# Output stage of a hybrid encoder block: y tiles in four pieces on ScalarE's queue, residual rows with them, w_out rows one per beat

## The chip, the cores and the metric
One Trainium2 chip, 8 cores. Each core computes one of the 8 batch elements from start to end; there is no traffic between cores. The metric is device time in microseconds (us) of the slowest core. Below, PE is TensorE, DVE is VectorE, ACT is ScalarE, POOL is GpSimd and SP is SyncE; SP, ACT and POOL each issue DMAs on a queue of their own.

## The reference, cut to what matters
```python
def rmsnorm(x, g):
    y = x * rsqrt(mean(x * x, axis=-1) + EPS)
    return y * g

h = rmsnorm(x, norm_g)                      # x: (8, 4096, 1024) float32
q, k, v, z_a, lr_f, lr_b, b_gate, c_gate, h_c, z_c = split(h @ w_in)
o = gla(q, k, v, forward) + gla(q, k, v, backward)      # 4 heads, dk 128, dv 256
y_a = rmsnorm(o, gla_norm_g) * silu(z_a)                # width 1024
y_c = b_gate * conv3(c_gate * h_c) * silu(z_c)          # width 1024
x = x + concatenate([y_a, y_c]) @ w_out                 # (4096, 2048) @ (2048, 1024)
out = rmsnorm(x, final_g)
```

## The kernel before, in words
Every engine runs an order of work written out by hand, in "beats". Beats 0 to 31 normalise x and begin the convolution group. Then each head h has two passes over the 32 token tiles: pass 1 (beats `b1(h, i)`) projects v and z and runs one scan; pass 2 (beats `b2(h, i)`) runs the other scan and gives the tile's y. The convolution's matrix products fill up the beats of heads 0 to 2. What y the kernel has goes, transposed, to a scratch array in DRAM (`yT_scratch`, 16 chunks of 128 channels; chunks 0 to 5 are heads 0 to 2, 6 and 7 are head 3, 8 to 15 the convolution).

The output product is done in pass 2 of head 3, the last 250 us, together with that head's attention. Four token tiles make a group gq of 512 tokens. For each group, `yT_scratch` chunks 8 to 15 and 0 to 5 are loaded into SBUF (`hT`, two buffers, groups alternate; the buffers lie over parts of h that are dead by then). Chunks 6 and 7 of a tile are that tile's own y: DVE writes `ytok` (function `y`, L957) and SP's queue transposes it into `hT` with a DMA (`y4_tr`, L1353).

One beat of this stage, on PE: scores of tile i+1, one scan step and `o_proj` of tile i, `out_main(i)` for the first half of the 1024 output columns (14 products of 128x512, L528), `out_finish(i-1)` (the last 4 products of the tile before, which wait for its transpose, L538), `out_main(i)` for the second half. `out_main` waits at every fourth tile for the group's load (semaphore `s_y4`). On DVE: `y(i)`, `final(i-2)` (L980), `resid(i-1)` (adds the rows of x, L968). On ACT: `att_b(i+1)` (L710), `rms_o(i)` (L627 to L631), `rms_out(i-1)` (L736 to L740), which waits for `resid(i-1)`. On POOL: one cast of the state and `out_store(i-2)` (L1205), a DMA of 512 KB.

On SP, in this order in beat i: a transpose of k every fourth beat, the load of the z gate `t2i` of tile i+2 (L1330), `y4_tr(i)`, in beats with i % 4 == 1 the two loads of the next group (L1362 of 1024 KB, L1363 of 768 KB), then `x4_load(i+2)` (L1370, 512 KB), which waits for `resid(i-1)`. Group 0 is loaded from ACT's queue in beat 25 of pass 1 of head 3 (L781, L782), group 1 and the row `final_g` (`fg`) from SP's in beat 0 of pass 2.

The weight w_out goes into `hT` too: rows 8 to 15 (chunks of 128 rows, 256 KB in SBUF) straight from DRAM on POOL's queue, four at a time in beats 3 and 7 of pass 1 of head 3 (L1264), rows 0 to 7 through `wst` with a scale on POOL (L1200).

Of the kernel before, what the change touches and what calls it, by code (L numbers as in the profile page):

```python
# [6 lines left out]
F32 = mybir.dt.float32  # L7
# [124 lines left out]
def build():  # L132
# [17 lines left out]
    with ExitStack() as st:  # L150
        def sb(name, shape, dt, stack=st):
            return stack.enter_context(nc.sbuf_tensor(name, shape, dt))

        def sem(name):
            return st.enter_context(nc.semaphore(name))
# [23 lines left out]
        def yt_c(gq, c0, c1):  # L179
            o = (2 - 2 * (gq % 2)) * KC * 512  # L180
            return hT[:, o + c0 * 512:o + c1 * 512].rearrange("p (c s) -> p c s", c=c1 - c0)
# [48 lines left out]
        with ExitStack() as pw:  # L230
# [2 lines left out]
            whk = sb("whk_sb", [128, KC, 128], BF16, pw)  # L233
            whvz = sb("whvz_sb", [128, KC, 512], BF16, pw)

        x4 = [sb("x4_%d" % i, [128, D], F32) for i in range(3)]
        r4 = [sb("r4_%d" % i, [128, D], F32) for i in range(3)]
        fg = sb("fg", [128, D], F32)


        with ExitStack() as p1:
# [54 lines left out]
        s_wo, s_wst = [sem("wo%d_loaded" % i) for i in range(8)], [sem("wst%d_loaded" % i) for i in range(2)]  # L296
        s_wsc = sem("wo_scaled")
        s_fg = sem("fg_loaded")
        s_y4 = [sem("yt_loaded%d" % i) for i in range(2)]
        s_yq = [sem("y%d_transposed" % i) for i in range(2)]  # L300
        s_x4 = [sem("x4_loaded%d" % i) for i in range(3)]
# [7 lines left out]
        with nc.Block() as block:  # L309
            @block.tensor  # L310
            def _(e):
# [200 lines left out]

                def out_main(t, halves=(0, 1)):
                    if t % 4 == 0:
                        e.wait_ge(s_y4[(t // 4) % 2], 32 * (t // 8 + 1))
                    for half in halves:
                        bank = 2 * (t % 2) + half
                        if t >= 2:
                            e.wait_ge(s_r, 2 * (t - 2) + half + 1)
                        else:  # L520
                            e.wait_ge((s_ef1, s_eb1, s_qb, s_kb)[bank], NG * NH)
                        for c in (8, 9, 10, 11, 12, 13, 14, 15, 0, 1, 2, 3, 4, 5):
                            if t == 0 and half == 0:
                                if c >= 8:
                                    e.wait_ge(s_wo[c - 8], 16)
                                else:
                                    e.wait_ge(s_wsc, 8)
                            ins = e.matmul(pb[bank][:, :], lhsT=yt_c(t // 4, c, c + 1)[:, 0, (t % 4) * 128:(t % 4 + 1) * 128],  # L528
                                           rhs=wo_t(c)[:, half * 512:(half + 1) * 512], start=(c == 8), stop=False)
                    if half == 1:  # L530
                        ins.then_inc(s_main, 1)
# [88 lines left out]
            def _(e):  # L620
# [98 lines left out]
                def rms_out(t):  # L719
# [19 lines left out]
                    e.wait_ge(s_ln4, t + 1)  # L739
                    e.activation(out=rstd, in_=lnv, func=AF.Exp, scale=-0.5).then_inc(s_rstd4, 1)  # L740

                out_junk = conv_rest[:, 0:512].bitcast(BF16)
                e.wait_ge(s_pad, 1)
                e.activation(out=stat4[:, 0:1], in_=stat4[:, 1:2], func=AF.Exp).then_inc(s_tab, 1)
# [18 lines left out]
                for h in range(NH):  # L763
                    for i in range(NT):
                        G, jj = divmod(i, 4)
                        if jj == 0 and G < NG - 1:
                            decays_f(h, G + 1)
                        vz(h, i)
                        if jj == 0 and G < NG - 1:
                            decays_b(h, G + 1)  # L770
                            growths(h, G + 1)
                        if jj == 3 and G < NG - 2:
                            gates(h, G + 2, 6, 1)
                        if i % 2 == 1:
                            z_pair(16 * h + i // 2)
                        if h == 3 and i == 25:
                            for k in range(2):
                                e.wait_ge(s_yst[k], 16 * 24)
                                e.wait_ge(s_ycst[k], 16 * NU // 2)
                            e.wait_ge(s_vz, 3 * NT + 24)  # L780
                            e.dma_start(out=yt_c(0, 8, 16), in_=yT_v[:, 8:16, 0:512]).then_inc(s_y4[0], 16)  # L781
                            e.dma_start(out=yt_c(0, 0, 6), in_=yT_v[:, 0:6, 0:512]).then_inc(s_y4[0], 16)  # L782
                        for u, p in PARTS[b1(h, i)]:
                            conv(u, p)
                    att_b(h, 0)
                    for i in range(NT):
                        if i + 1 < NT:
                            att_b(h, i + 1)
                        if h == 3:
                            rms_o(h, i)  # L790
                            if i:
                                rms_out(i - 1)
                            continue
                        rms_o(h, i)
                        if i == 25:
# [288 lines left out]
            def _(e):  # L1084
# [118 lines left out]
                def out_store(t):  # L1203
                    e.wait_ge(s_fin, t + 1)
                    e.dma_start(out=out_d[t * 128:(t + 1) * 128, :], in_=r4[t % 3][:]).then_inc(s_out[t % 3], 16)  # L1205

                e.memset(stat4[:], 0.0).then_inc(s_pad, 1)
                load_conv_part(0, Z)
                e.memset(ident[:], 0.0).then_inc(s_pad, 1)
# [36 lines left out]
                for h in range(NH):  # L1246
                    for i in range(NT):
# [9 lines left out]
                            t2z(16 * h + i // 2)  # L1257
                        for u, p in late(i, b, 2):
                            yc_out(u, p)
                        if h == 3 and jj == 3 and G < 2:  # L1260

                            e.wait_ge(s_vz, 3 * NT + 4 * (G + 1))
                            for c in range(12 - 4 * G, 16 - 4 * G):
                                e.dma_start(out=wo_t(c), in_=wo_d[c]).then_inc(s_wo[c - 8], 16)  # L1264
                        if h == 3 and 12 <= i < 24 and (i - 12) % 3 < 2:
                            wo_scale((i - 12) // 3 * 2 + (i - 12) % 3)
                    for i in range(NT):
# [20 lines left out]
            def _(e):  # L1288
# [64 lines left out]
                    e.dma_start_transpose(out=yt_c(t // 4, 6, 8)[:, :, (t % 4) * 128:(t % 4 + 1) * 128],  # L1353
                                          in_=ytok[(t // 2) % 2][:].rearrange("p j n t -> p (j n t)")[:, (t % 2) * 256:(t % 2) * 256 + 256]).then_inc(s_yq[t % 2], 16)

                def yt_load(gq):
                    if gq == 1:
                        e.wait_ge(s_vz, 4 * NT)
                    else:
                        e.wait_ge(s_main, 4 * (gq - 1))  # L1360
                    tok = slice(gq * 512, (gq + 1) * 512)
                    e.dma_start(out=yt_c(gq, 8, 16), in_=yT_v[:, 8:16, tok]).then_inc(s_y4[gq % 2], 16)  # L1362
                    e.dma_start(out=yt_c(gq, 0, 6), in_=yT_v[:, 0:6, tok]).then_inc(s_y4[gq % 2], 16)  # L1363

                def x4_load(t):
                    if t == 0:
                        e.wait_ge(s_pc[B], NU)
                    if t >= 3:
                        e.wait_ge(s_r, 2 * (t - 2))
                    e.dma_start(out=x4[t % 3][:], in_=x_d[t * 128:(t + 1) * 128, :]).then_inc(s_x4[t % 3], 16)  # L1370

                def wst_load(j):
# [19 lines left out]
                for h in range(NH):  # L1392
                    for i in range(NT):
# [9 lines left out]
                        if i == 30:  # L1403
                            k2_tr(h, 0)
                            k2_tr(h, 1)
                        if h == 3 and i >= 29:
                            x4_load(i - 29)
                    for i in range(4, 7):
                        t2_load(h, i)
                    for i in range(NT):  # L1410
# [10 lines left out]
                            yc_store(u, p)  # L1421
                        if h == 3:
                            y4_tr(i)
                        if h == 3 and i == 0:
                            yt_load(1)
                            e.dma_start(out=fg[:], in_=fg_d.partition_broadcast(128)).then_inc(s_fg, 16)
                        if h == 3 and i % 4 == 1 and 1 < i < 28:
                            yt_load(i // 4 + 1)
                        if h == 3 and 1 <= i < NT - 2:
                            x4_load(i + 2)  # L1430
                    if h < 3:
                        y_out(h, NT // 2 - 1)
                        y_store(h, NT // 2 - 1)
# [43 lines left out]
```

## Time and profile before

| | |
|---|---|
| time, 3 runs | median 1186.15 us (1181.73 to 1187.71) |
| the profiled execution's own time | 1187.18 us |
| span of its slowest core (core 1) | 1185.6 us; the 8 cores 1170.7 to 1185.6 |
| PE busy | 1136.1 us (96%) |
| DVE, ACT, POOL busy | 738.0, 696.0, 460.0 us |
| DMA | 147.90 MB, mean 125 GB/s |
| landing of a load of 1024 KB / 768 KB of y, median | 7.3 / 12.3 us |

All times in rows are us from the start of that core's span unless marked ns. "PE pb L538 <- DMA hT<-ytok" reads: PE, at line 538, waited for a DMA that writes `hT` from `ytok`. Names are without their buffer numbers; `x4` shows as x and `r4` as r. PEclk is the share of TensorE's full clock that was granted. A DMA's landing time counts from its issue. The core shown is core 1 unless a line says otherwise.

### The profile page before, as it was taken

The numbers are of one execution on the slowest core, as the hardware profiler recorded it, in microseconds if no ns is written. First come the engines' busy times: TensorE is split into PE (matmuls) and PEld (weight loads), VectorE is DVE, ScalarE is ACT, GpSimd is POOL, SyncE is SP. The second block draws the span as 40 slices with busy tenths as digits, with TensorE's granted clock in tenths as the row PEclk, the third lists the DMA queues.
The fourth block names the chain that finished last, engine by engine and source line by source line (L and its number), as shares of the span: only waits on it lengthen the run. The fifth ranks groups of instructions, "written<-read, shape, count | busy, mean of one in ns | idle before, by whom it ended". The sixth has DMA issues, their size and how long they took to land.

```text
span 1185.6 us, 25356 instructions; the slowest of 8 cores (1170.7 to 1185.6 us)
## 1 busy us (share of the span) xinstructions
PE 1136.1 (96%) x5940; PEld 550.4 (46%) x5940; DVE 738.0 (62%) x1298; ACT 696.0 (59%) x1805; POOL 460.0 (39%) x760
## 2 busy tenths in 40 slices
PE   5999999999999999999999999999999999999897
PEld 3445444445554444555544445554444444444443
DVE  4676666656677766677776657667766444443444
ACT  5667667755566777555667765656677433333232
POOL 4555553443443444444434343343566211111111
PEclk9999999999999999999999999999999999999999
DMA  9864052153462312536314243433365877777783
GB/s 225 196 180 147 23 85 72 54 116 90 93 124 61 82 59 76 105 93 121 86 47 93 59 107 85 95 90 68 79 164 169 238 207 222 223 209 178 224 230 114
DMA packets 148479, 147.90 MB, mean 125 GB/s; under 512 B 71600, under 2 KB 120880, under 8 KB 147824
## 3 DMA queue, kind: packets, MB, share of 16 engines
q1 hardware_dynamic: 134192, 110.82, 34.0%
q0 software_dynamic: 12320, 33.63, 13.8%
q10 hardware_dynamic: 1824, 1.84, 0.5%
q8 instruction: 55, 0.90, 0.3%
q14 instruction: 88, 0.72, 0.2%
HBM read 101.87 MB, written 46.14 MB: 125 GB/s over the span
## 4 chain that ended last, share of the span: by engine, by line
PE 64%; ACT 11%; issue 10%; DMA 8%; DVE 6%; DVEq 1%; ACTq 0%; POOL 0%; SPq 0%; POOLq 0%
PE pb L334 34%; PE pb L528 12%; PE pb L433 5%; DMA hT<-ytok 5%; PE pb L538 2%; DMA wc<-wcv 2%; ACT cumb L684 1%; DVE qb L881 1%; ACT v L693 1%; PE pb L399 1%; DVE kf L890 1%; PE pb L505 1%; ACT spb L667 1%; PE pb L507 1%; PE pb L510 1%
## 5 line engine op out<-in xcount | busy, mean ns | idle before, releaser
L334 PE MATMUL pb<-hT,wc 128*128 128x512 bf16 x2040 | 472.8, 379 | 5.3 <-DMA wc<-wcv 2.9
L334 PEld LDWEIGHTS pb<-hT,wc 128*128 128x128 bf16 x2040 | 196.9, 98 | 214.4 <-issue 11.3
L433 PE MATMUL pb<-whvz_sb,hT 128*128 128x512 bf16 x1024 | 239.0, 379 | 0.0
L528 PE MATMUL pb<-hT 128*128 128x512 bf16 x896 | 207.2, 383 | 0.1
L1187 POOL TENSOR_SCALAR s2c<-s,Dall 128x256 bf16<-128x256 f32 x124 | 64.2, 518 | 233.0 <-DVE s L919 231.5
L1149 POOL TENSOR_TENSOR yc<-t,bz 128x512 bf16<-128x512 f32 (+2 forms) x64 | 81.3, 1271 | 176.1 <-DVE t L851 176.1
L433 PEld LDWEIGHTS pb<-whvz_sb,hT 128*128 128x128 bf16 x1024 | 98.9, 98 | 107.0 <-issue 0.6
L528 PEld LDWEIGHTS pb<-hT 128*128 128x128 bf16 x896 | 88.4, 99 | 101.5 <-issue 4.9
L919 DVE SCALAR_TENSOR_TENSOR s<-s,Dall,pb 128x256 f32<-128x256 f32 x240 | 113.8, 474 | 30.8 <-POOL sst L1176 19.4
L710 ACT ACTIVATE attm<-pb 128x128 bf16<-128x128 f32 x128 | 35.4, 277 | 145.7 <-PE pb L483 138.6
L1193 POOL TENSOR_TENSOR zc<-zc,sgz 128x512 f32<-128x512 f32 x64 | 89.9, 1404 | 63.7 <-ACT sgz L703 63.5
L736 ACT ACTIVATE conv_rest<-r 128x1024 bf16<-128x1024 f32 x31 | 32.8, 1057 | 127.3 <-DVE r L968 127.3
L1176 POOL TENSOR_SCALAR sst<-s,Dall 128x256 bf16<-128x256 f32 x124 | 61.9, 500 | 115.9 <-DVE s L919 96.4
L935 DVE CAST_PREDICATED attm<-maskp,pb 128x128 bf16<-128x128 uint16 x128 | 37.1, 290 | 105.6 <-ACT attm L710 103.0
L909 DVE COPY zc<-pb 128x256 f32<-128x256 f32 x128 | 53.8, 420 | 61.7 <-ACT sgz L697 59.1
L957 DVE SCALAR_TENSOR_TENSOR ytok<-pb,stat,t2i 128x256 bf16<-128x256 f32 x112 | 53.9, 482 | 60.3 <-ACT stat L631 60.3
L693 ACT ACTIVATE v<-pb 128x256 bf16<-128x256 f32 x128 | 48.3, 377 | 72.5 <-PE pb L433 72.3
L827 DVE TENSOR_TENSOR bz<-pb,sg 128x512 f32<-128x512 f32 x64 | 44.3, 692 | 57.7 <-ACT sg L646 57.7
L859 DVE TENSOR_TENSOR_SCAN cumf<-rm,spf 128x512 f32<-128x512 f32 x32 | 39.3, 1229 | 36.9 <-ACT spf L665 36.8
L399 PE MATMUL pb<-hT,whq_sb 128*128 128x512 bf16 x256 | 60.5, 379 | 0.7 <-DVE u L834 0.7
L416 PE MATMUL pb<-hT,whk_sb 128*128 128x512 bf16 x256 | 60.5, 379 | 0.4 <-DVE bz L838 0.4
L968 DVE TENSOR_TENSOR r<-pb,x 128x512 f32<-128x512 f32 x64 | 41.2, 686 | 26.1 <-PE pb L538 26.1
(120 smaller groups left out, 1736.2 us busy)
## 6 DMA issues: line engine op xcount, KB each, us to landing
xt<-x SPq DMA_DIRECT2D x32, 512.0 KB, 5.9
x<-x SPq DMA_DIRECT2D x32, 512.0 KB, 5.1
out<-r POOLq DMA_DIRECT2D x31, 512.0 KB, 5.3
t_scratch<-zc SPq DMA_DIRECT2D x56, 256.0 KB, 2.2
t2i<-t_scratch SPq DMA_DIRECT2D x112, 128.0 KB, 2.6
wc<-wcv POOLq DMA_DIRECT2D x32, 256.0 KB, 7.3
hT<-yT_scratch SPq DMA_DIRECT2D x7, 1024.0 KB, 7.3
yT_scratch<-yc SPq DMA_DIRECT2D x48, 128.0 KB, 2.8
```

Of the source, the lines that this page charges most:

```text
L334: ins = e.matmul(pb[p][:, :], lhsT=wc[c % 2][p][:, k, :], rhs=h_grp(g, k), start=(k == 0), stop=(k == KC - 1))
L399: ins = e.matmul(pb[bank][:, :], lhsT=whq[:, k, :], rhs=h_grp(g, k), start=(k == 0), stop=(k == KC - 1))
L416: ins = e.matmul(pb[bank][:, :], lhsT=whk[:, k, :], rhs=h_grp(g, k), start=(k == 0), stop=(k == KC - 1))
L433: ins = e.matmul(pb[bank][:, :], lhsT=h_blk(n, k), rhs=whvz[:, k, :], start=(k == 0), stop=(k == KC - 1))
L528: ins = e.matmul(pb[bank][:, :], lhsT=yt_c(t // 4, c, c + 1)[:, 0, (t % 4) * 128:(t % 4 + 1) * 128], rhs=wo_t(c)[:, half * 512:(half + 1) ...
L693: e.activation(out=v[:, n, :], in_=pb[bank][:, 0:256], func=AF.Copy).then_inc(s_v, 1)
L919: e.scalar_tensor_tensor(out=s32[s % 3][:], in0=s32[(s - 1) % 3][:], scalar=decay, in1=pb[7][:, 0:256], op0=ALU.mult, op1=ALU.add).then_in ...
L957: e.scalar_tensor_tensor(out=o, in0=pb[obank(h, i)][:, 0:256].rearrange("p (j t) -> p j t", j=2), scalar=stat_cols(NT + a)[2], in1=t2.rear ...
L1149: e.tensor_tensor(out=yc[u % 2][:, lo:hi], in0=tt1[:, lo:hi], in1=bzt[u % 2][:, lo:hi], op=ALU.mult).then_inc(s_yc, 1)
L1176: e.tensor_scalar(out=sst[:, m, :], in0=s32[s % 3][:], scalar1=Dall[:, h % 2, n:n + 1], scalar2=1.0, op0=ALU.mult, op1=ALU.mult).then_inc( ...
L1187: e.tensor_scalar(out=s2c[i % 2][:], in0=s32[s % 3][:], scalar1=Dall[:, 1 - h % 2, n:n + 1], scalar2=1.0, op0=ALU.mult, op1=ALU.mult).then ...
L1193: e.tensor_tensor(out=zc[P % 3][:], in0=zc[P % 3][:], in1=sgz[P % 2][:], op=ALU.mult).then_inc(s_t2z, 1)
```

## The change
1. `yt_load`: each group is loaded in four pieces (chunks 8 to 11, 12 to 15, 0 to 2, 3 to 5) with 16 counts each, so `out_main` waits for 64. Group 0 is issued from POOL's queue, one piece per beat in beats 25 to 28 of pass 1 of head 3, on a semaphore of its own (`s_y40`). The other groups are issued from ACT's queue: group 1 in beats 0 and 1 of pass 2, groups 2 to 7 two pieces in the beat with i % 4 == 1 and two in the next.
2. `x4_load`: rows 0 to 2 are issued on SP's queue in beats 22 to 24 of pass 1 instead of 29 to 31, all others on ACT's queue behind `rms_out(i-1)`, ahead of the pieces of the same beat.
3. `fg` is allocated ahead of `x4` and `r4`, and so lies with `x4` over the convolution's weights; it is loaded in beat 3 of pass 1 of head 3.
4. w_out rows 8 to 15 are issued one per beat in beats 4 to 11 instead of four at a time in beats 3 and 7.

```diff
--- before.py
+++ after.py
@@ -233,9 +233,9 @@
             whk = sb("whk_sb", [128, KC, 128], BF16, pw)
             whvz = sb("whvz_sb", [128, KC, 512], BF16, pw)
 
+        fg = sb("fg", [128, D], F32)
         x4 = [sb("x4_%d" % i, [128, D], F32) for i in range(3)]
         r4 = [sb("r4_%d" % i, [128, D], F32) for i in range(3)]
-        fg = sb("fg", [128, D], F32)
 
 
         with ExitStack() as p1:
@@ -296,6 +296,7 @@
         s_wo, s_wst = [sem("wo%d_loaded" % i) for i in range(8)], [sem("wst%d_loaded" % i) for i in range(2)]
         s_wsc = sem("wo_scaled")
         s_fg = sem("fg_loaded")
+        s_y40 = sem("first_yt_loaded")
         s_y4 = [sem("yt_loaded%d" % i) for i in range(2)]
         s_yq = [sem("y%d_transposed" % i) for i in range(2)]
         s_x4 = [sem("x4_loaded%d" % i) for i in range(3)]
@@ -512,7 +513,11 @@
 
                 def out_main(t, halves=(0, 1)):
                     if t % 4 == 0:
-                        e.wait_ge(s_y4[(t // 4) % 2], 32 * (t // 8 + 1))
+                        if t == 0:
+                            e.wait_ge(s_y40, 64)
+                        else:
+
+                            e.wait_ge(s_y4[(t // 4) % 2], 64 * (t // 8 + (t // 4) % 2))
                     for half in halves:
                         bank = 2 * (t % 2) + half
                         if t >= 2:
@@ -739,6 +744,21 @@
                     e.wait_ge(s_ln4, t + 1)
                     e.activation(out=rstd, in_=lnv, func=AF.Exp, scale=-0.5).then_inc(s_rstd4, 1)
 
+                def yt_load(gq, part):
+                    if gq == 1:
+                        e.wait_ge(s_vz, NT * NH)
+                        for k in range(2):
+                            e.wait_ge(s_yst[k], 16 * 24)
+                            e.wait_ge(s_ycst[k], 16 * NU // 2)
+                    else:
+                        e.wait_ge(s_main, 4 * (gq - 1))
+                    c0, c1 = ((8, 12), (12, 16), (0, 3), (3, 6))[part]
+                    e.dma_start(out=yt_c(gq, c0, c1), in_=yT_v[:, c0:c1, gq * 512:(gq + 1) * 512]).then_inc(s_y4[gq % 2], 16)
+
+                def x4_load(t):
+                    e.wait_ge(s_r, 2 * (t - 2))
+                    e.dma_start(out=x4[t % 3][:], in_=x_d[t * 128:(t + 1) * 128, :]).then_inc(s_x4[t % 3], 16)
+
                 out_junk = conv_rest[:, 0:512].bitcast(BF16)
                 e.wait_ge(s_pad, 1)
                 e.activation(out=stat4[:, 0:1], in_=stat4[:, 1:2], func=AF.Exp).then_inc(s_tab, 1)
@@ -773,13 +793,6 @@
                             gates(h, G + 2, 6, 1)
                         if i % 2 == 1:
                             z_pair(16 * h + i // 2)
-                        if h == 3 and i == 25:
-                            for k in range(2):
-                                e.wait_ge(s_yst[k], 16 * 24)
-                                e.wait_ge(s_ycst[k], 16 * NU // 2)
-                            e.wait_ge(s_vz, 3 * NT + 24)
-                            e.dma_start(out=yt_c(0, 8, 16), in_=yT_v[:, 8:16, 0:512]).then_inc(s_y4[0], 16)
-                            e.dma_start(out=yt_c(0, 0, 6), in_=yT_v[:, 0:6, 0:512]).then_inc(s_y4[0], 16)
                         for u, p in PARTS[b1(h, i)]:
                             conv(u, p)
                     att_b(h, 0)
@@ -790,6 +803,14 @@
                             rms_o(h, i)
                             if i:
                                 rms_out(i - 1)
+                            if 1 <= i < NT - 2:
+                                x4_load(i + 2)
+                            if i < 2:
+                                yt_load(1, 2 * i)
+                                yt_load(1, 2 * i + 1)
+                            elif i % 4 in (1, 2) and 5 <= i < 28:
+                                yt_load(i // 4 + 1, 2 * (i % 4) - 2)
+                                yt_load(i // 4 + 1, 2 * (i % 4) - 1)
                             continue
                         rms_o(h, i)
                         if i == 25:
@@ -1204,6 +1225,15 @@
                     e.wait_ge(s_fin, t + 1)
                     e.dma_start(out=out_d[t * 128:(t + 1) * 128, :], in_=r4[t % 3][:]).then_inc(s_out[t % 3], 16)
 
+                def yt_load(gq, part):
+                    if part == 0:
+                        for k in range(2):
+                            e.wait_ge(s_yst[k], 16 * 24)
+                            e.wait_ge(s_ycst[k], 16 * NU // 2)
+                        e.wait_ge(s_vz, 3 * NT + 24)
+                    c0, c1 = ((8, 12), (12, 16), (0, 3), (3, 6))[part]
+                    e.dma_start(out=yt_c(gq, c0, c1), in_=yT_v[:, c0:c1, gq * 512:(gq + 1) * 512]).then_inc(s_y40, 16)
+
                 e.memset(stat4[:], 0.0).then_inc(s_pad, 1)
                 load_conv_part(0, Z)
                 e.memset(ident[:], 0.0).then_inc(s_pad, 1)
@@ -1257,11 +1287,13 @@
                             t2z(16 * h + i // 2)
                         for u, p in late(i, b, 2):
                             yc_out(u, p)
-                        if h == 3 and jj == 3 and G < 2:
-
-                            e.wait_ge(s_vz, 3 * NT + 4 * (G + 1))
-                            for c in range(12 - 4 * G, 16 - 4 * G):
-                                e.dma_start(out=wo_t(c), in_=wo_d[c]).then_inc(s_wo[c - 8], 16)
+                        if h == 3 and 4 <= i < 12:
+
+                            c = i + 8 if i < 8 else i
+                            e.wait_ge(s_vz, 3 * NT + 4 * (i // 4))
+                            e.dma_start(out=wo_t(c), in_=wo_d[c]).then_inc(s_wo[c - 8], 16)
+                        if h == 3 and 25 <= i < 29:
+                            yt_load(0, i - 25)
                         if h == 3 and 12 <= i < 24 and (i - 12) % 3 < 2:
                             wo_scale((i - 12) // 3 * 2 + (i - 12) % 3)
                     for i in range(NT):
@@ -1353,20 +1385,7 @@
                     e.dma_start_transpose(out=yt_c(t // 4, 6, 8)[:, :, (t % 4) * 128:(t % 4 + 1) * 128],
                                           in_=ytok[(t // 2) % 2][:].rearrange("p j n t -> p (j n t)")[:, (t % 2) * 256:(t % 2) * 256 + 256]).then_inc(s_yq[t % 2], 16)
 
-                def yt_load(gq):
-                    if gq == 1:
-                        e.wait_ge(s_vz, 4 * NT)
-                    else:
-                        e.wait_ge(s_main, 4 * (gq - 1))
-                    tok = slice(gq * 512, (gq + 1) * 512)
-                    e.dma_start(out=yt_c(gq, 8, 16), in_=yT_v[:, 8:16, tok]).then_inc(s_y4[gq % 2], 16)
-                    e.dma_start(out=yt_c(gq, 0, 6), in_=yT_v[:, 0:6, tok]).then_inc(s_y4[gq % 2], 16)
-
                 def x4_load(t):
-                    if t == 0:
-                        e.wait_ge(s_pc[B], NU)
-                    if t >= 3:
-                        e.wait_ge(s_r, 2 * (t - 2))
                     e.dma_start(out=x4[t % 3][:], in_=x_d[t * 128:(t + 1) * 128, :]).then_inc(s_x4[t % 3], 16)
 
                 def wst_load(j):
@@ -1403,8 +1422,11 @@
                         if i == 30:
                             k2_tr(h, 0)
                             k2_tr(h, 1)
-                        if h == 3 and i >= 29:
-                            x4_load(i - 29)
+                        if h == 3 and i == 3:
+                            e.wait_ge(s_pc[B], NU)
+                            e.dma_start(out=fg[:], in_=fg_d.partition_broadcast(128)).then_inc(s_fg, 16)
+                        if h == 3 and 22 <= i < 25:
+                            x4_load(i - 22)
                     for i in range(4, 7):
                         t2_load(h, i)
                     for i in range(NT):
@@ -1421,13 +1443,6 @@
                             yc_store(u, p)
                         if h == 3:
                             y4_tr(i)
-                        if h == 3 and i == 0:
-                            yt_load(1)
-                            e.dma_start(out=fg[:], in_=fg_d.partition_broadcast(128)).then_inc(s_fg, 16)
-                        if h == 3 and i % 4 == 1 and 1 < i < 28:
-                            yt_load(i // 4 + 1)
-                        if h == 3 and 1 <= i < NT - 2:
-                            x4_load(i + 2)
                     if h < 3:
                         y_out(h, NT // 2 - 1)
                         y_store(h, NT // 2 - 1)
```

## Rows read from the trace of the kernel before

**Rows 1.** Cores of the profiled execution: span and mean granted clock
```profile
core 3: 1170.7 us, clock 0.998
core 4: 1183.0 us, clock 0.997
```

**Rows 2.** Waits of PE, core 1, whole span: total, times, longest
```profile
PE pb L538 <- DMA hT<-ytok: 10.8, 6, 3.0
PE pb L448 <- DVE s L919: 5.7, 23, 0.5
```

**Rows 3.** Chain that ended last, core 1: start, duration, what
```profile
970.11 8.97 DMA hT<-ytok
...
980.24 3.02 PE pb L528 x14
...
1097.86 11.27 DMA hT<-ytok
...
1110.40 4.59 PE pb L528 x14
```

**Rows 4.** L528 of core 3: ns min/median/max, first and last start
```profile
L528 PE MATMUL pb<-hT x896: 376/379/379, 923.7 to 1160.9; 128*128 128x512 bf16 x180
```

**Rows 5.** L528 of core 1 and core 4, the same columns
```profile
L528 PE MATMUL pb<-hT x896: 376/379/634, 923.6 to 1175.8; 128*128 128x512 bf16 x180
...
L528 PE MATMUL pb<-hT x896: 376/379/631, 925.8 to 1173.2; 128*128 128x512 bf16 x180
```

**Rows 6.** Waits of PE on core 2, 880 us to the end
```profile
PE pb L528 <- DMA hT<-yT_scratch: 1.1, 1, 1.1
```

**Rows 7.** SP's queue in order of time, core 1: start, time to issue, what
```profile
963.90 0.52 SPq L1362 DMA_DIRECT2D hT<-yT_scratch  x1
...
965.57 0.34 SPq L1370 DMA_DIRECT2D x<-x  x1
```

**Rows 8.** DMAs in flight at 972 to 973.3, core 1: KB, us to landing
```profile
out<-r POOLq DMA_DIRECT2D x1, 512.0 KB, 8.7
```

**Rows 9.** DMAs issued at 957 to 959.5 and 960 to 963.5, core 1
```profile
out<-r POOLq DMA_DIRECT2D x1, 512.0 KB, 3.4
...
hT<-ytok SPq DMA_TRANSPOSE x1, 2.3
```

**Rows 10.** DMAs issued at 909 to 911, 911 to 914, 914 to 917, core 1
```profile
t_scratch<-zc SPq DMA_DIRECT2D x1, 256.0 KB, 2.4
...
hT<-yT_scratch ACTq DMA_DIRECT2D x1, 768.0 KB, 8.3
...
t_scratch<-zc SPq DMA_DIRECT2D x1, 256.0 KB, 6.4
```

**Rows 11.** Stretches of core 1: busy us per engine, then PEclk, DMA share, GB/s
```profile
933.00:940.00 7.00, 7.00 (x37) 3.43 (x36) 2.27 (x5) 2.71 (x9) 0.48 (x1) 1.00 1.09 345
...
1027.00:1042.00 15.00, 12.95 (x67) 6.20 (x65) 6.08 (x10) 5.39 (x18) 2.07 (x4) 1.00 0.94 251
...
1050.00:1080.00 30.00, 27.43 (x131) 12.70 (x130) 12.34 (x20) 9.69 (x31) 3.68 (x7) 0.94 0.82 223
```

**Rows 12.** ACT in order of time, core 1: the turn of a beat
```profile
974.58 0.20 ACT L740 ACTIVATE stat<-stat 128x1 f32<-128x1 f32 x1
975.27 0.28 ACT L710 ACTIVATE attm<-pb 128x128 bf16<-128x128 f32 x1 [0.49 <-PE pb L483]
```

**Rows 13.** ACT's queue, POOL and PE in order of time, core 1, ahead of the stage
```profile
912.42 0.60 ACTq L782 DMA_DIRECT2D hT<-yT_scratch  x1
912.75 1.27 POOL L1193 TENSOR_TENSOR zc<-zc,sgz 128x512 f32<-128x512 f32 x1
...
917.37 1.27 POOL L1193 TENSOR_TENSOR zc<-zc,sgz 128x512 f32<-128x512 f32 x1 [0.57 <-ACT sgz L703]
...
923.55 3.25 PE L528 MATMUL pb<-hT 128*128 128x512 bf16 x14
```

**Rows 14.** DMAs issued at 849 to 852.3, core 1
```profile
hT<-wo POOLq DMA_DIRECT2D x4, 256.0 KB, 7.1
```

## The prediction
> **What bounds the kernel now.** I read the page first: PE is busy 96% of the span, so only idle or slow PE time can be won, and the diff touches the last 250 us. Next the cores: they differ by 15 us, core 1 at 1185.6 (the page's span) and core 3 at 1170.7 [rows 1], and the slowest one is the metric. The waits of PE on core 1 name the reason: 10.8 us in six waits of `out_finish` for the transposed `ytok`, 3.0 at the longest [rows 2]. Core 3 has no such wait; the totals of cores 0, 2 and 4 to 7 are of the same kind (4.3 to 7.8, and 2.0 on core 6).
>
> The output stage gives the same answer. Core 3 starts its first and last `out_main` product 237.2 us apart [rows 4], 7.4 us for each of 32 tiles; core 4 needs 247.4 and core 1 252.2 [rows 5]. So core 1 loses 15.0 there against core 3: the 10.8 of waiting, and about 3.2 in the clock. A set of 14 products took 3.02, but behind a long wait it took 4.59 [rows 3], and this happened twice; the stretch around the first has a granted clock of 0.94 [rows 11], that is, a part of it at 1.2 instead of 2.4 GHz after the engine had stood idle.
>
> Why is the transpose late? In the chain it takes 8.97 and up to 11.27 [rows 3], undisturbed 2.3 [rows 9]. SP's queue shows what is ahead of it every fourth tile: 1024 KB, 768 KB and 512 KB, issued at 963.90 to 965.57 [rows 7], the transpose at 970.11. How much lateness is free: the 11.27 gave the longest wait, 3.0, so 8.3 us are hidden; the 8.97 accordingly cost about 0.7.
>
> **The change, step by step.**
>
> *Loads of groups 2 to 7 and residual rows off SP's queue.* This removes 2.3 MB from ahead of the late transpose in its own queue. The price of standing beside a load in another queue is bounded by two rows. From below it is nothing, 2.3 us as undisturbed. From above: SP's store of 256 KB took 6.4 instead of 2.4 with ACT's load in flight [rows 10], so 4.0 extra; and POOL's store, beside SP's backlog, took 8.7 instead of 3.4 [rows 8, 9], so 5.3 extra. A transpose then lands in 2.3 to 7.6, under 8.3 at both ends. I take 6.3 (the 4.0; the nearer row, since it has an ACT load beside an SP DMA). The six waits and the two slow sets go: 14.0 us on core 1, nothing on core 3.
>
> The rows say that another queue does not get its share at once, but it does get it sooner than its own queue's end. The Trainium skill (DMA: Bandwidth & Descriptors, section Issuing engines are not separate DMA queues) says that DMAs issued from different engines run on the same 16 DMA engines and interleave, and that spreading them saves only issue time; the store of 256 KB agrees as far as it goes, with 6.4 against 2.4. By that rule alone the transposes would stay as late as they are, and the change would be worth nothing; that case is rival 3.
>
> *The same loads come later.* This is the step that can take the gain back. Before, a group was issued at 963.90 for a tile that begins at about 982.8: 19 us. Now each piece stands behind `rms_out(i-1)`, which ends with L740 at 974.78 in beat 7 [rows 12]. Then come `x4_load` and the pieces 2 and 3, at 0.34 to 0.60 of issue each [rows 7, 13]; the last is issued at about 975.7. That leaves 7.1 us. Ahead of its end stand, since 967.4: rows of x and pieces 0 and 1 (1.57 MB), a store (0.52), a transpose and a t2i load (0.20), rows of x and pieces 2 and 3 (1.31): 3.6 MB. They move from about 968.7. At the 345 GB/s of a good stretch that takes 10.4 us, at the 251 of a poor one 14.3 [rows 11]: 979.1 to 983.0, with about 0.5 to the semaphore 979.6 to 983.5. Needed at 982.8. So in a poor stretch a wait of up to 0.7 or 0.8, in a good one none. Of the six groups on core 1, three went at about 250 (1027, 1059 and 1093 us); I take 3 x 0.8 = 2.4 on the slowest core. Bounds: 0 and, if the later store is ahead too (0.52 MB more at 251, 2.1 us), 6 x 2.9 = 17.
>
> *ACT's new work.* ACT was idle 0.49 us at the turn of the beat [rows 12], and `x4_load` at 0.34 fits into that. The pieces add two issues of 0.4 to 0.6 in two beats of four, so `att_b` is up to 1.2 late there. Behind it on ACT is `rms_o`, then DVE's `y` and the transpose: 6.3 + 1.2 = 7.5, still under 8.3, and it is the thinnest cover of the sum. On DVE, `resid` waited 0.35 for PE and takes up a part in each beat. PE needs its banks back 2.4 us later than it gets them. Cost 0; without cover, the 1.2 in 12 beats would be 14.
>
> *Group 0 on POOL's queue.* Before, ACT issued it at 912.0 and 912.42, landing after 8.3 at 920.8 [rows 10, 13]; PE begins at 923.55 [rows 13]. POOL issues behind its own work: piece 0 after the product of 912.75 at 914.0, piece 1 at 915.7, piece 2 after that of 917.37 at 918.7, piece 3 after one more cast (about 0.5), at 919.8. No row shows a POOL load of 1 KB runs. A POOL store took 3.4 [rows 9], four w_out loads 7.1 in the median [rows 14], up to 9.0 for the last. So the last piece lands from 923.2 to 928.8, a wait of 0 to 5.3. I take 4.5 us (three single pieces, spaced out, are nearer to the single store), 924.3: +0.8 on every core, since all begin alike. Core 2 had already waited 1.1 for this load on ACT's queue [rows 6]. The x rows that crowded 919 to 923 are gone, which speaks for the low end.
>
> The Trainium skill (DMA: Bandwidth & Descriptors, section Anatomy of one DMA) states about 2.0 us fixed cost of a DMA on POOL's path plus its bytes over 436 GB/s; as an estimate by that page, a piece of 384 KB would take 2.9, land at 922.7, and the 0.8 would be 0. The 3.4 for 512 KB undisturbed agrees with it (3.2 by the page).
>
> *The rest, at nothing.* POOL's four w_out issues at a time (2.2 us) became one of 0.55 per beat; PE's list has no wait that POOL ends, and its waits for DVE's state come to 5.7 us in 23 over the whole span, 0.5 at the longest [rows 2]; one such wait behind each of the two batches would be 1 us, and that goes for the better. `fg` and rows 0 to 2 of x are loaded earlier where the DMA queues have room. The new addresses change no duration. Cover for all: PE's 7.4 us beats (about 2 in pass 1). Without cover, the four POOL issues of group 0 would cost at most 4 x 0.57 = 2.3.
>
> **The sum.** Without any stall, the slowest core would be core 4: 925.8 + 237.2 + 9.8 of tail (core 3: 1170.7 - 1160.9) = 1172.8 [rows 1, 4, 5]. Add 0.8 at the start and 2.4 for groups: 1176.0. The profiled execution had 1.55 us outside its span: 1177.5 against its own 1187.18, so -9.7. It lies 1.03 above the median of the runs shown: 1176.5 expected of the median of the changed kernel. Its own range: 1172.3 (no waits, a little under 1173.3) to 1181.
>
> **Rivals.**
> 1. *The group loads become the wait.* PE then waits at L528 for `hT<-yT_scratch`. For it: 7.1 us from the last issue, while the 768 KB load took 12.3 in the median behind its 1024 KB. Against it: 3.6 MB fit at most rates seen. At about 2.3 us in each of six groups it gives 14 back, and the time is 1186.
> 2. *The same, past the clock's point* (the other side). If each wait reaches the 3.0 that slowed the clock before, each costs 3.0 + 1.6 = 4.6; six are 28, on every core, since all have the same 7.1 us. Then 1173.3 + 28 = 1201. It decides from 9.6 us of landing for the last piece.
> 3. *Nothing changes*: the transposes queue behind ACT's load as they did behind SP's. 1186.
> 4. *Group 0 late on POOL's queue* by the upper bound, 5.3: 1176.5 + 4.5 = 1181, or 1182.6 with a slow set behind it.
>
> **Numbers.** The bound for "no change" is 0.5% of 1186.15, or 5.9 us, about what a measurement of this kernel can tell. Forecast 0.55; rival 1 0.16; rival 2 0.12; rival 3 0.07; rival 4 0.10. Faster by over 0.5% (below 1180.2): the forecast's 0.55 and a share of rivals 1 and 4 just under the bound, 0.59. Slower (above 1192.1): rival 2, 0.12. The rest is 0.29. A range of 1172 to 1188 leaves out rival 2 and a little of the low end.
>
> **What would show it.** Right: PE's waits on L538 for `hT<-ytok` under 1 us in total, `hT<-ytok` at most 8 us to landing, all cores 237 to 241 from first to last L528, spans of the cores within 5 us. The group step: PE's waits on L528 for `hT<-yT_scratch` at each eighth part of the stage, 0 to 0.8 each. Start: first L528 at about 924.3 on core 1. Wrong: six waits of over 2 us at L528 and PEclk under 1 behind them (rivals 1, 2); waits on L538 as before (3); first L528 after 926 on core 1 (4).

## The result, and the profile after

The change brought no gain: ratio to before 1.004, 95% interval 1.0022 to 1.0058 (medians 1189.7 and 1186.2 us). So the changed kernel is 0.4% slower, which is clear of 1 but inside the 0.5% that the prediction calls "no change". The forecast was 1176.5 and faster, and 1189.7 lies above its range of 1172 to 1188. All medians and ratios here are of executions at the usual clock; some executions of either kernel, with one die or both at a lower clock, are longer and left out.

The waits of PE on core 1, whole span (total, times, longest), answer to [rows 2]; L533 is the old L528 and L543 the old L538:

```profile
PE pb L533 <- DMA hT<-yT_scratch: 8.9, 4, 5.2
...
PE pb L543 <- DMA hT<-ytok: 2.0, 1, 2.0
```

The six waits for the transposed `ytok` are gone, as forecast; one new one of 2.0 is there, and four for the loads of y, one of them 5.2. Core 3, which lost nothing before [rows 4], now has both kinds (its waits in the output stage, and its span):

```profile
PE pb L533 <- DMA hT<-yT_scratch: 5.2, 4, 2.8
PE pb L543 <- DMA hT<-ytok: 2.8, 1, 2.8
```
```profile
core 3: 1183.9 us, clock 0.995
```

1183.9 where it was 1170.7 [rows 1]. The spans of the 8 cores are nearer together, 1179.4 to 1188.2, and 4.3 us longer in the mean (1183.3 against 1179.0). So waits which some cores had, and core 1 most of, became waits of all cores.

Where on core 1: the chain of work that ended last around the start of the stage (start, duration, what), to hold against [rows 3] and the start at 923.55 in [rows 13].

```profile
922.07 8.32 DMA hT<-yT_scratch
...
930.74 5.10 PE pb L533 x14
...
938.64 6.09 DMA hT<-ytok
...
944.87 1.86 PE pb L543 x4
946.73 3.86 PE pb L533 x14
```

The last piece of group 0 lands 8.32 us after its issue on POOL's queue, not 4.5. In this execution core 1 as a whole comes 2.0 us later to this place than in the trace before (PE was ready at 925.57, before at 923.55); over the 8 cores the mean is the same (924.4 and 924.6), so this is no effect of the change. The last issue stands 3.5 us ahead of the moment at which PE is ready (3.5 to 3.6 on every core), as forecast (923.55 - 919.8 = 3.75). PE waits 5.2 for the piece and then does its first 14 products in 5.10 instead of 3.02. Tile 0's transpose, undisturbed 2.3, takes 6.09; PE waits another 2.0, and the next sets are slow again (1.86 for 0.86, 3.86 for 3.02). That is 5.2 + 2.1 + 2.0 + 1.8 = 11.1 us in 20. The granted clock stands with it (windows of core 1; PEclk is the third number from the end):

```profile
927.00:937.00 10.00, 6.26 (x24) 2.79 (x25) 0.81 (x3) 1.14 (x5) 1.26 (x1) 0.66 0.44 94
937.00:950.00 13.00, 11.00 (x48) 4.76 (x46) 3.17 (x7) 3.31 (x13) 0.96 (x2) 0.87 0.37 92
```

The granted clock is 0.66 and 0.87 there: behind 5 us of idling the engine ran a part of the time at 1.2 instead of 2.4 GHz. The queues around this place:

```profile
L1235 POOL DMA_DIRECT2D hT<-yT_scratch x4: 792/802/845, 915.8 to 922.1; - x4
...
DMA to landing us min/median/max: 5.8/6.8/8.3
```
```profile
937.86 1.44 ACTq L756 DMA_DIRECT2D hT<-yT_scratch  x2
938.64 1.25 SPq L1385 DMA_TRANSPOSE hT<-ytok  x1
```

The first are the four pieces on POOL's queue (ns to issue, first and last start, us to landing). The second fence shows what stands ahead of tile 0's transpose: two pieces of group 1, 1 MB, issued 0.8 us before it on ACT's queue (e7 below takes them away). For tile 0 only about 4 us are free (6.09 gave a wait of 2.0), since `out_finish(0)` follows the first `o_proj` after barely more than a beat.

The other three waits of core 1 are for groups 2 to 7, 3.8 us in all; over the cores 1.9 to 4.8. Sum for core 1 against an undisturbed 237.2: 11.1 at the start and 3.8 later, 15 us. Before it was 15.0, at other places. The 2.6 us between the two spans of core 1 (1188.2 and 1185.6) are then mostly the 2.0 by which it came later.

### The profile page after: what moved, and what is told of

It reads as the page before. It is cut to its first block, busy times and chain, and to the rows that moved or that the text cites. A ratio compares the mean times of both kernels' runs of the same rounds, so it can differ in the third digit from the quotient of the medians.

```text
span 1188.2 us, 25415 instructions; the slowest of 8 cores (1179.4 to 1188.2 us)
## 1 busy us (share of the span) xinstructions
PE 1137.1 (96%) x5940; PEld 549.5 (46%) x5940; DVE 738.6 (62%) x1298; ACT 695.9 (59%) x1805; POOL 463.1 (39%) x764
## 4 chain that ended last, share of the span: by engine, by line
PE 67%; ACT 10%; issue 9%; DMA 7%; DVE 5%; POOL 1%; ACTq 1%; DVEq 1%; SPq 0%; POOLq 0%
PE pb L335 34%; PE pb L533 14%; PE pb L434 6%; DMA hT<-yT_scratch 3%; PE pb L543 2%; DMA wc<-wcv 2%; PE pb L417 1%; PE pb L400 1%; ACT cumb L689 1%; ACT v L698 1%; PE pb L506 1%; DVE qb L902 1%; PE pb L508 1%; ACT spb L672 1%; PE pb L511 1%
## 5 line engine op out<-in xcount | busy, mean ns | idle before, releaser
L533 PE MATMUL pb<-hT 128*128 128x512 bf16 x896 | 206.6, 383 | 9.1 <-DMA hT<-yT_scratch 8.9
L1208 POOL TENSOR_SCALAR s2c<-s,Dall 128x256 bf16<-128x256 f32 x124 | 63.4, 512 | 237.4 <-DVE s L940 228.6
L533 PEld LDWEIGHTS pb<-hT 128*128 128x128 bf16 x896 | 88.0, 99 | 111.6 <-issue 14.8
L1158 POOL TENSOR_SCALAR t<-u,cst_sb 128x512 f32<-128x512 f32 (+2 forms) x64 | 51.0, 796 | 11.5 <-DVE u L855 10.8
```

The source lines that it names most:

```text
L1208: e.tensor_scalar(out=s2c[i % 2][:], in0=s32[s % 3][:], scalar1=Dall[:, 1 - h % 2, n:n + 1], scalar2=1.0, op0=ALU.mult, op1=ALU.mult).then ...
```

## The experiments

All are set against the kernel before on the same chip; the base of a diff is the changed kernel unless said otherwise. There were three chips (e1, e2, e3 and e5; e6 to e9; e10 to e13), so runs of different groups are compared by their ratios. Parts of a diff that only keep counts and guards in step are left out.

**e1 and e2: group 0 off POOL's queue.**

> The changed kernel with group 0 loaded as before: two DMAs on ScalarE's queue in beat 25; all else as changed. Theory S (the loss sits at the start of the output stage, where the pieces of group 0 on POOL's queue land 5 us late): the 5.2 us wait, the slow set behind it (5.10 for 3.02) and part of the 2.0 us wait of tile 0 go, so 7 to 10 us less than the changed kernel: about 1181, 0.993 to 0.996 of before. Theory G (the pieces of groups 2 to 7 come too late and that is what eats the gain): at most 2 us less than the changed kernel, about 1188.

```diff
 # ScalarE, pass 1 of head 3 (POOL's yt_load removed)
+if h == 3 and i == 25:
+    e.dma_start(out=yt_c(0, 8, 16), in_=yT_v[:, 8:16, 0:512]).then_inc(s_y40, 16)
+    e.dma_start(out=yt_c(0, 0, 6), in_=yT_v[:, 0:6, 0:512]).then_inc(s_y40, 16)
```

> The changed kernel with the four pieces of group 0 issued in the same beats 25 to 28, but on ScalarE's queue instead of POOL's. If POOL's queue is what makes the pieces late: the last lands in 4 to 5 us, first product at most 1 us late, time as with the two DMAs in beat 25, about 1181. If it is the splitting over four beats (last issue at about 920 to 922, beside the transposes of k): a wait of 3 to 5 us stays and the time is that of the changed kernel, about 1190.

```diff
 # ScalarE, pass 1 of head 3 (POOL's yt_load removed)
+if h == 3 and 25 <= i < 29:
+    c0, c1 = ((8, 12), (12, 16), (0, 3), (3, 6))[i - 25]
+    e.dma_start(out=yt_c(0, c0, c1), in_=yT_v[:, c0:c1, 0:512]).then_inc(s_y40, 16)
```

Measured: e1 0.9984 (0.9968 to 1.0001), 1183.7; e2 0.9977 (0.9959 to 0.9994), 1182.9. Both are some 7 us under the changed kernel in ratio (0.6%), and the two do as well as one another: neither the splitting nor the four beats cost anything, the move to POOL did. The four pieces of e2 on ACT's queue, in the same beats (core 1):

```profile
L803 ACTq DMA_DIRECT2D hT<-yT_scratch x4: 366/374/407, 915.3 to 920.6; - x4
...
DMA to landing us min/median/max: 5.1/5.6/6.0
```

They land in 5.1 to 6.0 where POOL's needed 5.8 to 8.3, and PE's first wait is 0 to 0.7 over the cores. This speaks for theory S. But two things moved at once, since the issue comes at another moment of the beat: on ACT the last piece is issued 6.1 to 6.4 us ahead of the moment at which PE is ready, on POOL, behind its own work, 3.5 to 3.6. The last piece lands in 4.4 to 6.5 over the cores (mean 5.2), in the changed kernel in 5.8 to 8.5 (mean 6.9). With POOL's moment and ACT's landing the first wait would still be about 2.0 (estimate: 5.2 + 0.35 from landing to the first product - 3.55), so of the 3.7 us that it lasts in the mean more than half is the moment, and 1.7 the landing.

The rest is not free: the slowest core still waits.

```profile
PE pb L533 <- DMA hT<-yT_scratch: 3.1, 3, 1.8
PE pb L543 <- DMA hT<-ytok: 2.3, 1, 2.3
```

**e5: POOL's pieces alone.**

> The kernel before with one part of the change alone: group 0 in four pieces on POOL's queue in beats 25 to 28. Theory S: the wait of 3 to 5 us at the first product and the slow set behind it come on top of what the kernel before loses: 5 to 9 us slower than before, 1.004 to 1.008. Theory G, or if the lateness needs the other parts: no difference to before (within 2 us).

```diff
 # base: the kernel before. ScalarE's two loads of group 0 removed; POOL, pass 1 of head 3:
+if h == 3 and 25 <= i < 29:
+    yt_load(0, i - 25)        # on s_y40, as in the changed kernel
```

Measured: 1.0132 (1.0091 to 1.0173), 1199.9, worse than either theory gave. The slowest core:

```profile
PE pb L542 <- DMA hT<-ytok: 12.3, 7, 3.2
PE pb L532 <- DMA hT<-yT_scratch: 8.3, 1, 8.3
```

The wait at the first product is 7.3 to 9.6 us over the cores, against 2.6 to 5.2 with the rest of the change. The last piece lands only 10.6 to 12.9 us after its issue. In this kernel the three residual rows (1.5 MB) are still issued on SP's queue at that time. So moving them early goes with a first wait that is some 4 us shorter where group 0 is on POOL's queue; without that (e8) it brings nothing that can be measured.

**e8: the rest alone.**

> The kernel before with the rest of the change alone: final_g and the first three residual rows loaded early over the dead weights, w_out rows one per beat; the loads of the y groups and the later rows stay where they were. Every theory so far: the same as before within 2 us, since they keep these parts at nothing; at most the first products of core 2's kind start 1 us earlier.

```diff
 # base: the kernel before
+fg = sb("fg", [128, D], F32)            # ahead of x4 and r4
 # SyncE, pass 1 of head 3
-if h == 3 and i >= 29: x4_load(i - 29)
+if h == 3 and i == 3: (load of fg)
+if h == 3 and 22 <= i < 25: x4_load(i - 22)
 # POOL: w_out rows 8 to 15 one per beat in beats 4 to 11
```

Measured: 1.0011 (0.9993 to 1.003), the same as before within the interval. That fits the prediction, which had these parts at nothing; the interval does not rule out a cost of up to 3.6 us.

**e3: the pieces of a group in one beat.**

> The changed kernel with all four pieces of groups 2 to 7 in the beat with i % 4 == 1, 7.4 us earlier for the last two. Theory G: the waits for hT<-yT_scratch behind the first (3.8 us on core 1, with the clock up to 5) go: 4 to 5 us less, about 1185. Theory S: what goes is small beside the start, 2 to 4 us, and the 5 us wait ahead of the stage stays, about 1187. Against both: four pieces behind the residual rows delay ScalarE by 2 us in that beat and the transpose by as much, waits for hT<-ytok come back, no gain.

```diff
-elif i % 4 in (1, 2) and 5 <= i < 28: (two pieces each)
+elif i % 4 == 1 and 5 <= i < 28:
+    for part in range(4):
+        yt_load(i // 4 + 1, part)
```

Measured: 1.0034 (1.0014 to 1.0054), 1190.5, no gain. Its slowest core:

```profile
PE pb L543 <- DMA hT<-ytok: 10.0, 5, 3.5
PE pb L533 <- DMA hT<-yT_scratch: 3.4, 1, 3.4
```

The waits for groups 2 to 7 went to zero on all cores (the 3.4 is group 0), and the waits for the transpose came back, up to 3.5, though the load now stands in another queue. So the "against both" outcome. The second of these waits in order of time (core 7; ACT's issues, the transpose in the chain, PE):

```profile
1009.92 2.77 ACTq L756 DMA_DIRECT2D hT<-yT_scratch  x4
```
```profile
1014.96 8.43 DMA hT<-ytok
```
```profile
1023.53 1.84 PE L543 MATMUL pb<-hT 128*128 128x512 bf16 x4 [2.65 <-DMA hT<-ytok]
```

Two causes add up here. ACT needs 2.77 us to issue the four pieces, and its `att_b`, DVE's `ytok` (9.9 us after the one before instead of 7.45) and the transpose all come 2.5 later. Then the transpose takes 8.43. What is hidden of it is 8.43 - 2.65 = 5.8 us; before, it was 8.2 to 8.3. Over the waits of cores 1 and 7 for groups 2 to 7 in e3 the landings are 5.4 to 9.8 (before on core 1 9.0 to 11.3) and the hidden part 4.9 to 6.3. With the old cover of 8.3 only two of them, 8.43 and 9.76, would have been waits, of 0.1 and 1.5. By this estimate most of what came back is ACT's time to issue. The load in the other queue makes the transposes late too, but less than in SP's own.

**e7: group 1 one beat later.**

> As e2, with group 1's pieces alone moved from beats 0 and 1 to 1 and 2. If tile 0's transpose is late because two pieces of group 1 are issued 0.8 us ahead of it: its wait of 1.1 to 2.3 us goes, 1 to 2 us less than e2, about 1181. If it is late by itself (only 4.3 us are free for tile 0): no change.

```diff
 # base: e2
-if i < 2: yt_load(1, 2 * i); yt_load(1, 2 * i + 1)
+if 1 <= i < 3: yt_load(1, 2 * i - 2); yt_load(1, 2 * i - 1)
```

Measured: 0.9981 (0.9962 to 0.9999), as e2. Tile 0's wait is gone on all 8 cores, so the two pieces ahead of it were its cause; but the time did not move (e2 0.9977). The slowest core waits for the groups instead:

```profile
PE pb L533 <- DMA hT<-yT_scratch: 7.3, 4, 2.3
```

**e6 and e13: smaller lots, and their place on ACT.**

> Group 0's four pieces on ScalarE's queue in beats 25 to 28 (as in e2), and the later groups issued ahead of rms_out instead of behind it, in smaller lots: group 1 in beats 1 and 2, groups 2 to 7 one piece in the beats with i % 4 == 0 and 1 and two with i % 4 == 2, so that the last is issued about 12 us ahead of its need and never more than 0.8 MB stand ahead of a transpose. If the remaining 5 to 6 us (waits of 0.5 to 2.4 for late pieces, 1 to 2 for tile 0's transpose) come from when the pieces are issued: all of it goes, stage 237 to 238 us on every core, about 1176, 0.991 to 0.993 of before. Against: the output stage's DMA load (about 230 GB/s of the 250 to 345 seen) makes some wait in any order, 2 us or less gained on e2, about 1182.

```diff
 # base: e2, its pieces of groups 1 to 7 behind x4_load removed
 rms_o(h, i)
+if i in (1, 2):
+    yt_load(1, 2 * i - 2); yt_load(1, 2 * i - 1)
+elif 4 <= i < 28 and i % 4 < 3:
+    yt_load(i // 4 + 1, i % 4)
+    if i % 4 == 2:
+        yt_load(i // 4 + 1, 3)
 if i:
     rms_out(i - 1)
```

> The fast version e6 with the pieces in the same beats and lots, but behind rms_out and x4_load as in the changed kernel. Tells the place in ScalarE's order from the lots. If the lots do it: as e6, 1177. If the lateness of the last two pieces does it (they are again issued 7 us ahead of their need): waits of 0.3 to 2 us at every fourth tile come back, 2 to 4 us over e6, about 1180.

e13 has e6's lines behind `rms_out` and `x4_load` instead of ahead of them. Measured: e6 0.9924 (0.99 to 0.9947), 1176.8; e13 0.9954 (0.9941 to 0.9966), 1177.6. Both beat both kernels. In e6 PE's waits in the stage show no DMA on 7 of 8 cores (the eighth has one of 0.4), and the slowest core's first and last `out_main` products start 237.4 us apart. The transposes are not quick there: the longest of a core lands in 6.2 to 8.7 us (in e13 4.8 to 6.2), and all but that 0.4 of it is hidden. The slowest core of e13 has one wait, of 0.3.

```profile
L533 PE MATMUL pb<-hT x896: 376/379/380, 927.9 to 1165.3; 128*128 128x512 bf16 x180
```

In e13 the last two pieces are issued as late as in the changed kernel. What differs from e7 is that piece 0 alone, 512 KB, went one beat ahead of piece 1. The waits of up to 2.4 us on all cores in e7 became waits of 0.3 to 1.3 on four. So most of them came from how much was issued shortly ahead of the last piece, and little from its place on ACT. The intervals of e6 and e13 overlap; that the place brings something is suggested by e13's waits that are left, not settled.

**e11: group 0 on POOL, priced in e6.**

> The fast version e6 with group 0 alone put back on POOL's queue. Prices POOL's queue where nothing else is lost: a wait of 2.6 to 5.2 us at the first product and a slow set behind it, 5 to 8 us over e6, about 1184, and the rest of the stage at 237 to 240 us. If the loss at the start needs group 1 issued behind it: 3 us over e6 or less.

```diff
 # base: e6
-(pieces of group 0 on ScalarE's queue)
+(pieces of group 0 on POOL's queue, beats 25 to 28)
```

Measured: 0.9978 (0.9968 to 0.9988), 1180.8, 4.0 us over e6 in the medians and 0.5%, or 6, in the ratios. That is near the low end of the 5 to 8 expected. The slowest core:

```profile
PE pb L533 <- DMA hT<-yT_scratch: 3.8, 1, 3.8
```
```profile
L533 PE MATMUL pb<-hT x896: 378/379/632, 930.0 to 1169.4; 128*128 128x512 bf16 x180
```

One wait (2.7 to 4.2 over the cores) and a slow set: the stage takes 239.4 instead of 237.4. Group 1 is issued a beat later here and tile 0 waits for nothing, so the cost at the start does not need it.

**e9, e10 and e12: why POOL's pieces are late.**

> The changed kernel with the two transposes of k issued ahead of the pieces 2 and 3 of group 0 (beat 28 of SP's order instead of 30). If POOL's pieces are late because the transposes run among them: the last lands in 4 to 5 us instead of 6.4 to 8.5, the first product waits under 1.5 us, 4 to 6 us less than the changed kernel, about 1185. If POOL's queue is slow beside any DMA of SP: the wait stays at 3 to 5 us and the time at 1190.

> The changed kernel with the two transposes of k issued ahead of pieces 1 to 3 of group 0 (beat 27 of SP's order), which the run e9 did not bring about. If the transposes among POOL's pieces make them late: pieces 2 and 3 land in 4 to 5 us, the first product waits under 1.5 us, 4 to 6 us less than the changed kernel, about 1185. If POOL's path is slow by itself: the wait of 3 to 5 us stays, about 1190.

> The changed kernel with POOL's four pieces one beat earlier (24 to 27). If each piece needs 6 to 8 us on POOL's path and the start is late by when the last is issued: about 2 us (one beat) less wait at the first product, 1.5 to 3 us in all, and more (up to 6) if the last piece then lands ahead of the transposes of k. If POOL's cast is what holds the pieces: no change.

```diff
 # SyncE, e9 (28) and e10 (27)
-if i == 30: k2_tr(h, 0); k2_tr(h, 1)
+if i == (27 if h == 3 else 30): k2_tr(h, 0); k2_tr(h, 1)
 # POOL, e12
-if h == 3 and 25 <= i < 29: yt_load(0, i - 25)
+if h == 3 and 24 <= i < 28: yt_load(0, i - 24)
```

e9: 1.0041 (1.0023 to 1.0058). It came out as a repeat of the changed kernel, since in SP's order the two transposes of k still stood behind a store of the z gate that waits for POOL, and were issued between pieces 2 and 3 as before. e10 did bring them ahead: 1.0046 (1.0031 to 1.0061), no better. Pieces on its slowest core:

```profile
L1235 POOL DMA_DIRECT2D hT<-yT_scratch x4: 789/800/842, 915.5 to 921.4; - x4
...
DMA to landing us min/median/max: 5.6/5.8/6.7
```

The last piece lands in 5.3 to 6.8 over the cores (mean 5.9) instead of 5.8 to 8.5, and PE's first waits are 2.0 to 3.6 instead of 2.6 to 5.2, a mean of 2.7 against 3.7. So the transposes of k ahead of the last piece cost about 1 us. That the time did not fall with it is not explained; its slowest core waits longer for the later groups (10.7 us in six waits, the first among them).

e12: 1.001 (0.9998 to 1.0022), 1185.2, the time of before. The last piece now goes out 4.8 to 5.1 us ahead of PE, and ahead of the transposes of k. The first waits are 0 to 0.9. The four pieces of the slowest core:

```profile
L1235 POOL DMA_DIRECT2D hT<-yT_scratch x4: 795/812/842, 910.6 to 919.1; - x4
...
DMA to landing us min/median/max: 5.1/5.3/5.8
```

The last piece lands in 4.7 to 5.4 on the 8 cores, mean 5.0, no later than in e2 on ACT's queue (mean 5.2). So POOL's queue does not by itself land these pieces later. What it costs in the changed kernel is its moment: the last issue comes 3.5 us ahead of PE, and behind the transposes of k, where landing takes 5.8 to 8.5. What within that traffic makes it so long (the transposes, a store of 256 KB, the piece issued 1.3 us ahead) was taken apart only as far as e10 does.

## Why the prediction was wrong, point by point

**Right.** The transposes of groups 2 to 7: with the loads in another queue and no large lot ahead, none was over its cover (up to 7.3 us to landing over the cores, 8.3 hidden), and the 14 us were really there: in e6 the slowest core's stage takes 237.4 us instead of 252.2. The 6.3 us that I took from the store of 256 KB is near the longest on core 1, 6.1 and 6.8. Against rival 3, the transposes did not stay as late as they were. By the Trainium skill (DMA: Bandwidth & Descriptors, section Issuing engines are not separate DMA queues), DMAs of different engines interleave on the same DMA engines; the traces agree in so far as tile 0's transpose took 6.1 us behind 1 MB of another queue, and up to 9.8 behind 1.8 MB (e3). So another queue gives less shelter than a smaller lot does.

**Wrong, the step "Group 0 on POOL's queue".** The mechanism was in the prediction, and the moment of the last issue was right (3.75 us ahead of PE forecast, 3.5 measured). The term that failed is the landing of the last piece. I took 4.5 us and so +0.8 on each core. Measured: 5.8 to 8.5, mean 6.9, and another 0.35 from landing to the first product, which I had left out; so +2.6 to +5.2, mean 3.7, and on core 1 2.1 more through the clock. The row I leaned on was an undisturbed store (3.4); the w_out loads (7.1 in the median) and the moment, with a store of 256 KB and two transposes beside it, were the nearer case. Without the transposes ahead of the last piece it lands in 4.7 to 5.4 (e12), near my 4.5. So what I mis-sized is the traffic of that moment, not the queue. The upper bound of 5.3 held. By the Trainium skill (DMA: Bandwidth & Descriptors, section Anatomy of one DMA) the estimate was 2.9. The traces do not agree here: beside this traffic the four pieces of core 1 took 5.8 to 8.3.

**Missing: group 1.** I had costed groups 2 to 7 only, so group 1 stood at nothing without a reason. Group 1's first pieces went ahead of tile 0's transpose, which has 4 us of cover and not 8.3: 0.9 to 2.8 on every core. Before, SP's order had this transpose first.

**Right in kind, low in size: the same loads come later.** 2.4 on the slowest core was forecast; 3.8 on core 1, with 1.9 to 4.8 over the cores. Of the two things in that sum, the 7.1 us from the last issue to the need is not enough for a wait (e13 keeps it and has hardly any); the 3.6 MB that must be moved by then weigh more: with 0.5 MB of them issued a beat earlier the waits nearly went.

**ACT's new work and the rest at nothing.** Held, for lots of two pieces. ACT at the turn of a beat with two pieces, against [rows 12]:

```profile
989.77 0.28 ACT L715 ACTIVATE attm<-pb 128x128 bf16<-128x128 f32 x1 [1.43 <-issue]
```

1.43 of issue where it had been idle for 0.49, so `att_b` comes about 0.9 later, and no wait of PE is for it. With four pieces in a beat this cover is used up: that is the larger part of what e3 lost. The rest is e8.

**The sum of errors.** Against 1172.8 for the slowest core without a stall I added 3.2; it was 15, and 1172.8 + 15 gives the span of 1188.2 within 0.5. In my terms: group 0 with its slow set 7.3 instead of 0.8, group 1 3.8 instead of 0, groups 2 to 7 3.8 instead of 2.4. Nearest was rival 4, with its sign (first product after 926 on core 1; it was 930.74) and its 1182.6 with a slow set; it had 0.10. It does not reach the measured time alone. Rival 1 is there only as the 3.8.

## What to carry to other kernels

Moving a load to another queue shields a small urgent DMA from it only in part. Issuing the load in smaller lots, one per beat, took nearly all the waits away here (e6, e13), though transposes still took up to 8.7 us in e6 where 2.3 is undisturbed. Count the issuing engine's own time: four DMAs in one beat of ACT put its next work 2.5 us back (e3). When a wait is removed from the slowest of several cores, price what the change adds on every core, above all at the first use, where the pipeline has least slack. When a load goes to another engine, ask first how far ahead of its need that engine will issue it, and behind which other DMAs; price it by a row with that traffic, not by an undisturbed one.

## What the runs showed of the hardware that was not expected

The same four loads took 366 to 407 ns each to issue on ACT's queue (e2) and 792 to 845 ns on POOL's (the changed kernel). The last of them, 384 KB, landed in 4.4 to 6.5 us on ACT's queue, in 4.7 to 5.4 on POOL's when issued ahead of the two transposes of k (e12), in 5.3 to 6.8 when these were issued two pieces earlier (e10), in 5.8 to 8.5 right behind the first of them, and in 10.6 to 12.9 with SP's residual rows beside it as well (e5).
